# Sums of squares, copy slices and the last down block moved in a one-core decoder layer

### What is the reference?

```python
def rmsnorm(x, g):
    xf = x.astype(jnp.float32)
    y = xf * lax.rsqrt(jnp.mean(xf * xf, axis=-1, keepdims=True) + EPS)
    return (y * g.astype(jnp.float32)).astype(x.dtype)

def half_ffn(x, g, w_gate, w_up, w_down):
    h = rmsnorm(x, g)
    return x + 0.5 * ((jax.nn.silu(h @ w_gate) * (h @ w_up)) @ w_down)
...
        xp = half_ffn(xp, norm_ffn1[l], ffn1_w_gate[l], ffn1_w_up[l], ffn1_w_down[l])
...
        xp = xp + mp
...
        xp = half_ffn(xp, norm_ffn2[l], ffn2_w_gate[l], ffn2_w_up[l], ffn2_w_down[l])
...
    y_prompt = rmsnorm(xp, norm_final)
```

### What was edited?

The last nine units of the first FFN issue no slices; the others issue 1 and 2 in turn (before: 1, 1, 2). At the start of the second FFN each chunk's square is added to the sum one chunk later, from two buffers in turn, the product of the sums with ones stands after S1 (before: after g2; the order is g1, S1, g2), and VectorE's scaling step stands ahead of the split lo6(5). In the second FFN's down part the eviction uses a buffer of its own (gd), each chunk counts two steps, the last pair of the last phase is multiplied chunk by chunk, and ScalarE makes the squares and the scaled xg of the final norm, which VectorE made before.

```diff
@@ -173,8 +173,8 @@
     return 4
 
 
-def down_emptied(ph, dp):
-    return DC * ph + 2 * dp + 2
+def down_emptied(ph, d):
+    return 2 * (DC * ph + d) + 1
 
 
 def raw_count(n):
@@ -367,6 +367,8 @@
         h2l = at("h2l", A0 + 2 * DC * CHB, [P, DC, T], F32R)
         h2f = at("h2f", A0 + 2 * DC * CHB, [P, DC, T])
         s1 = at("s1", T0 + 4 * CHB, [P, 2, HT])
+        sq2 = [tmp[6], tmp[4]]
+        gd = at("gd", C0 + 1024 + 2 * CHB, [P, T])
         nrr = at("nrr", T0 + 5 * CHB, [P, T])
         s2 = at("s2", C0 + 1024, [P, 2, HT])
         s3 = at("s3", C0 + 1024 + CHB, [P, 2, HT])
@@ -827,7 +829,7 @@
             step = 0
             for u in range(U_F1, U_M3 - 1):
                 lo(u)
-                for _ in range(2 if u % 3 == 2 else 1):
+                for _ in range(0 if U_M1 - 9 <= u < U_M1 else 2 if u % 2 else 1):
                     sums_step(step)
                     step += 1
             assert counts == [16 * 4 * SLICES, 16 * 4 * SLICES], counts
@@ -1222,7 +1224,7 @@
                     act.activation(b12[:, c, :], xT[:, d, HT:T], ACT.Copy, scale=gain).then_inc(x2_done, 1)
                 else:
                     act.activation(b2f[:, :, c, :], two(xT[:, d, :]), ACT.Copy, scale=gain).then_inc(x2_done, 1)
-                act.activation((ssq if d == 0 else tmp[6])[:, :], xT[:, d, :], ACT.Square).then_inc(x2_done, 1)
+                act.activation((ssq if d == 0 else sq2[(d + 1) % 2])[:, :], xT[:, d, :], ACT.Square).then_inc(x2_done, 1)
                 act.wait_ge(x2_done, 2 * d + 1)
                 if d < 4:
                     act.activation(b1h[:, c, :], b1f[:, c, :], ACT.Copy)
@@ -1259,7 +1261,7 @@
                                 before = (ph, gr - 1) if gr else (ph - 1, F2_GROUPS[ph - 1] - 1)
                                 act.wait_ge(acc_free, F2_G0 + f2_emptied(*before, "u2"))
                             act.activation(s1[:, :, :], bank[:, 4:6, 0:HT], ACT.Copy).then_inc(s1_done, 1)
-                        if name == "g2" and gi == 0:
+                        if name == "S1" and gi == 0:
                             act.wait_ge(fms_ready, 1)
                             act.activation(nrr[:, :], nrr[:, :], ACT.Sqrt).then_inc(std_ready, 1)
                         if name == "S3":
@@ -1273,6 +1275,10 @@
                 for dp in range(DC // 2):
                     for q in range(2):
                         next_hi(f2_down(ph, dp, q))
+                    for d in range(2 * dp, 2 * dp + 2) if ph == 2 else ():
+                        act.wait_ge(down_ev, down_emptied(ph, d) + 1)
+                        act.activation((ssq if d == 0 else sq2[(d + 1) % 2])[:, :], xT[:, d, :], ACT.Square).then_inc(x2_done, 1)
+                        act.activation(xg[:, d, :], xT[:, d, :], ACT.Copy, scale=gn4[:, 3, d:d + 1]).then_inc(xg_ready, 1)
 
             act.wait_ge(fms_ready, 2)
             act.activation(st5[:, :], st5[:, :], ACT.Sqrt).then_inc(fstd_ready, 1)
@@ -1830,11 +1836,24 @@
                 tt(split6(wlo, n, k), raw6(n, k).rearrange("p k (e n) -> p e k n", e=2), split6(whi, n, k).bitcast(F32), ALU.subtract)\
                     .then_inc(lo6_done, 1)
 
+            def square_sum(d):
+
+                dve.wait_ge(x2_done, 2 * d + 2)
+                if d > 1:
+                    xs.wait()
+                ins = tt(ssq[:, :], ssq[:, :], sq2[(d + 1) % 2][:, :], ALU.add)
+                if d < DC - 1:
+                    xs.did(ins)
+                else:
+                    ins.then_inc(ssq_ready, 1)
+
             for d in range(DC):
                 g, c = group(U_M4 + d), d % 4
                 dve.wait_ge(grp_done, g + 1)
                 tt(two(xT[:, d, :]), acc(g), two(xT[:, d, :]), ALU.add).then_inc(acc_free, 1)
                 dve.wait_ge(acc_free, g + 1)
+                if d > 1:
+                    square_sum(d - 1)
                 dve.wait_ge(x2_done, 2 * d + 1)
                 if d < 4:
                     tt(t1[:, c, :], b1f[:, c, :], b12[:, c, :], ALU.subtract).then_inc(m_ready, 1)
@@ -1852,22 +1871,14 @@
                     tt(b2l[:, :, c, :], b2f[:, :, c, :], b2h[:, :, c, :].bitcast(F32), ALU.subtract).then_inc(xl_done, 1)
                     dve.wait_ge(xh_done, 2 * DC + 4 + 2 * c + 2)
                     tt(tl[:, :, c, :], tf[:, :, c, :], th[:, :, c, :].bitcast(F32), ALU.subtract).then_inc(xl_done, 1)
-                if d:
-                    dve.wait_ge(x2_done, 2 * d + 2)
-                    if d > 1:
-                        xs.wait()
-                    ins = tt(ssq[:, :], ssq[:, :], tmp[6][:, :], ALU.add)
-                    if d < DC - 1:
-                        xs.did(ins)
-                    else:
-                        ins.then_inc(ssq_ready, 1)
                 if d in (2, 3, 5, 6):
                     lo6(d - (2 if d < 4 else 3))
+            square_sum(DC - 1)
 
             lo6(4)
-            lo6(5)
             dve.wait_ge(fst_done, 1)
             ts(two(nrr[:, :]), bank[:, 2:4, 0:HT], 1.0 / D, EPS, ALU.mult, ALU.add).then_inc(fms_ready, 1)
+            lo6(5)
             low, high = slice(0, HT), slice(HT, T)
             A, B, C, E = (bank[:, k:k + 2, 0:HT] for k in (4, 6, 0, 2))
 
@@ -1884,6 +1895,17 @@
                 gi, c = f2_group(ph, gr), slice(2 * gr, 2 * gr + 2)
                 dve.wait_ge(hh_done, DFC + 2 * gi + (1 if half == low else 2))
                 tt(h2l[:, c, half], h2f[:, c, half], h2h[:, c, half].bitcast(F32), ALU.subtract).then_inc(hl_done, 1)
+
+            def last_sum(d):
+
+                dve.wait_ge(x2_done, 2 * DC + d + 1)
+                if d > 1:
+                    xs.wait()
+                ins = tt(ssq[:, :], ssq[:, :], sq2[(d + 1) % 2][:, :], ALU.add)
+                if d < DC - 1:
+                    xs.did(ins)
+                else:
+                    ins.then_inc(ssq_ready, 1)
 
             for ph in range(3):
                 for gr in range(F2_GROUPS[ph]):
@@ -1908,6 +1930,8 @@
                             if gr:
                                 h2_low(ph, gr - 1, high)
                         elif name == "g2":
+                            if ph and gr == 0:
+                                dve.wait_ge(down_ev, down_emptied(ph - 1, DC - 1) + 1)
                             tt(gs[:, :, low], A, scale_of(low), ALU.mult).then_inc(acc_free, 1)
                         elif name == "S3" and gi == 0:
                             dve.wait_ge(acc_free, F2_G0 + f2_emptied(ph, gr, "S2"))
@@ -1948,13 +1972,15 @@
                             dve.wait_ge(down_half, DC // 2 * ph + dp + 1)
                         else:
                             dve.wait_ge(grp_done, F2_G0 + n + 1)
-                        xs.wait()
-                        tt(two(tmp[6][:, :]), bank[:, k:k + 2, 0:HT], two(nrr[:, :]), ALU.mult).then_inc(down_ev, 1)
-                        dve.wait_ge(down_ev, DC * ph + d + 1)
-                        xs.did(tt(xT[:, d, :], xT[:, d, :], tmp[6][:, :], ALU.add))
-                        if ph == 2:
-                            xs.wait()
-                            prep(3, d)
+                        free = down_emptied(ph, d)
+                        if free > 1:
+                            dve.wait_ge(down_ev, free - 1)
+                        tt(two(gd[:, :]), bank[:, k:k + 2, 0:HT], two(nrr[:, :]), ALU.mult).then_inc(down_ev, 1)
+                        dve.wait_ge(down_ev, free)
+                        tt(xT[:, d, :], xT[:, d, :], gd[:, :], ALU.add).then_inc(down_ev, 1)
+                        if ph == 2 and d > 1:
+                            last_sum(d - 1)
+            last_sum(DC - 1)
 
             dve.wait_ge(fst_done, 2)
             ts(st5[:, :], bank[:, 2, 0:5], 1.0 / D, EPS, ALU.mult, ALU.add).then_inc(fms_ready, 1)
@@ -2436,7 +2462,7 @@
                     if gr:
                         pe.wait_ge(acc_free, F2_G0 + f2_emptied(ph, gr - 1, {"g1": "g2", "S2": "u2", "S1": "S4"}[name]))
                     else:
-                        pe.wait_ge(down_ev, down_emptied(ph - 1, 3 if name == "S1" else 2))
+                        pe.wait_ge(down_ev, down_emptied(ph - 1, 7 if name == "S1" else 5))
                 elif name in ("g1", "S2", "S1"):
                     pe.wait_ge(acc_free, group(U_M4 + {"g1": 5, "S2": 6, "S1": 7}[name]) + 1)
                 elif name == "g2":
@@ -2459,32 +2485,34 @@
             def down_pair(ph, dp):
 
                 k0, last = (4, 0)[dp % 2], F2_GROUPS[ph] - 1
-                for q in range(2):
+                by_chunk = ph == 2 and dp == DC // 2 - 1
+                for e, q in ((0, 0), (0, 1), (1, 0), (1, 1)) if by_chunk else ((0, 0), (1, 0), (0, 1), (1, 1)):
                     n, kq = f2_down(ph, dp, q), down_k(ph, q)
-                    lo6_wait(pe, n)
-                    if q == 0:
+                    if e == 0:
+                        lo6_wait(pe, n)
+                    if e == q == 0:
                         if dp < 2:
```

(32 more changed lines are left out.)

### What does the profiler show before the change?

How to read it: one execution, slowest core, us unless ns; L and a number is a source line. 1 busy time by engine, 2 the same in 40 slices (tenths; PEclk the granted TensorE clock), 3 DMA queues, 4 the chain that set the end, 5 groups by cost and what they waited for, 6 DMA issues and landing times.

```text
span 1378.0 us, 26792 instructions
## 1 busy us (share of the span) xinstructions
PE 1332.5 (97%) x11340; PEld 1276.3 (93%) x11340; DVE 735.3 (53%) x1137; ACT 558.2 (41%) x875; POOL 457.7 (33%) x305
## 2 busy tenths in 40 slices
PE   6999999999999998999999999999999999999997
PEld 5999899999999998999865569999999999999996
DVE  4777333340033375745667752222687746764775
ACT  5766622231122321222467754333555413442441
POOL 4430355665466654544035435444200000000000
PEclk9999999999999999999999999999999999999999
DMA  8631277895688898764444343323435534652521
GB/s 298 224 122 61 66 198 198 225 242 148 159 214 212 221 258 201 194 158 110 149 156 171 137 138 92 92 91 107 153 110 181 171 120 131 192 167 81 179 65 63
DMA packets 164183, 215.45 MB, mean 156 GB/s; under 512 B 7206, under 2 KB 153354, under 8 KB 161860
## 3 DMA queue, kind: packets, MB, share of 16 engines
q1 hardware_dynamic: 131852, 134.48, 31.0%
q0 software_dynamic: 32016, 79.70, 22.3%
q10 hardware_dynamic: 232, 0.09, 0.0%
HBM read 210.49 MB, written 54.09 MB: 192 GB/s over the span
## 4 chain that ended last, share of the span: by engine, by line
PE 86%; DVE 4%; DMA 3%; ACT 3%; issue 1%; POOL 1%; SPq 0%; ACTq 0%; DVEq 0%
PE bank L2108 47%; PE bank L2455 15%; PE bank L2477 9%; PE bank L2045 6%; PE bank L1970 4%; DMA raw<-w_mix_in 2%; DMA w<-w_cmpv 1%; PE bank L2234 1%; POOL sm L846 1%; PE bank L2261 1%; DVE tmp L1335 1%; ACT sm L1090 1%; PE bank L2307 1%; ACT XT1h L945 0%; PE bank L2292 0%
## 5 line engine op out<-in xcount | busy, mean ns | idle before, releaser
L742 POOL TENSOR_TENSOR wlo<-raw,whi 128x1024 fp32r<-128x1024 f32 (+3 forms) x121 | 294.3, 2434 | 357.1 <-ACT whi L902 356.8
L902 ACT ACTIVATE whi<-raw 128x1024 fp32r<-128x1024 f32 (+3 forms) x122 | 127.3, 1046 | 405.5 <-PE bank L2108 382.4
L2108 PE MATMUL bank<-xh,whi 128*128 128x260 f32 x1312 | 266.4, 284 | 4.5 <-DVE xl L1346 4.2
L2108 PE MATMUL bank<-xh,wlo 128*128 128x260 f32 x1312 | 265.1, 284 | 0.0
L2108 PE MATMUL bank<-xl,whi 128*128 128x260 f32 x1312 | 264.8, 283 | 0.0
L2108 PEld LDWEIGHTS bank<-xh,whi 128*128 128x128 f32 x1312 | 203.4, 189 | 5.6 <-DVE xl L1346 4.6
L2108 PEld LDWEIGHTS bank<-xh,wlo 128*128 128x128 f32 x1312 | 203.0, 189 | 0.0
L2108 PEld LDWEIGHTS bank<-xl,whi 128*128 128x128 f32 x1312 | 202.6, 189 | 0.0
L1209 ACT ACTIVATE whi<-raw 128x1024 fp32r<-128x1024 f32 (+1 forms) x101 | 101.4, 1033 | 77.5 <-PE bank L2477 59.6
L1830 DVE TENSOR_TENSOR wlo<-raw,whi 128x1024 fp32r<-128x1024 f32 (+1 forms) x101 | 120.1, 1198 | 20.0 <-ACT whi L1209 20.0
L1398 DVE TENSOR_TENSOR tmp<-bank,rr 128x520 f32<-128x520 f32 x44 | 30.8, 700 | 145.7 <-PE bank L2108 145.6
(11 more groups left out here) (422 smaller groups left out, 3060.6 us busy)
## 6 DMA issues: line engine op xcount, KB each, us to landing
raw<-weight_sum SPq DMA_DIRECT2D x44, 512.0 KB, 4.1
raw<-w_mix_in SPq DMA_DIRECT2D x17, 1024.0 KB, 5.6
weight_sum<-ffn_w_up POOLq DMA_DIRECT2D x33, 512.0 KB, 6.7
weight_sum<-ffn_w_gate POOLq DMA_DIRECT2D x33, 512.0 KB, 5.4
raw<-ffn_w_gate SPq DMA_DIRECT2D x11, 1024.0 KB, 7.2
raw<-ffn_w_up SPq DMA_DIRECT2D x11, 1024.0 KB, 7.5
weight_sum<-weight_sum POOLq DMA_DIRECT2D x22, 512.0 KB, 7.2
raw<-ffn_w_gate SPq DMA_DIRECT2D x22, 512.0 KB, 4.4
```

The source lines that it names most:

```text
L742: pool.tensor_tensor(tile(wlo, w, k, u), raw_tile(u), tile(whi, w, k, u).bitcast(F32), ALU.subtract)\
L902: act.activation(dst, src, ACT.Copy).then_inc(hi_done, 1)
L2108: ins = pe.matmul(acc(g)[:, h, :], w[:, u % WS, c, :], x[:, h * HT:(h + 1) * HT], start=(c == 0 and n == 0), stop=(c == k - 1 and n == 2))
```

### What were the times without the change?

| what | value |
|---|---|
| median of 3 runs | 1382.75 us (1381.34 to 1384.86) |
| profiled execution, its own time | 1380.04 us |
| its span | 1378.0 us |
| busy: PE (TensorE) / DVE (VectorE) / ACT (ScalarE) / POOL (GpSimd) | 97% / 53% / 41% / 33% |
| PE share of the chain that ended last | 86% |
| mean granted TensorE clock | 0.994 |
| DMA engines' share, 260 to 300 us / 480 to 505 us / 505 to 520 us | 0.93 / 0.98 / 0.79 |
| 495 to 535 us: queue of the loads (q1) / of the slices (q0), share of 16 engines | 41.9% / 36.4% |
| GpSimd's split of 128x1024 | 2.40 us |
| ScalarE's square of 128x520 | 0.63 us |

### Faster or slower?

Run time went down by 0.7%.

The changed kernel takes 1371.93 us (median of 6 runs, 1370.64 to 1373.5), the kernel before 1382.05 us (median of 6): the ratio is 0.993, with a 95% interval of 0.992 to 0.994.

A forecast was written before the change was run, and what follows sets the result against it. TensorE, busy 97% of the span, sets the pace; only its waits and the tail can shrink. 3.8 + 0.8 + 1.7 = 6.3 us gained, so 1376.5 us, range 1374.0 to 1379.5.

The forecast's parts named there:

- The step that failed: End of the first FFN: without slices w_mix_in's load lands near 519 us, shrinking TensorE's 4.2 us wait; 3.8 us gained.
- The second step that failed: Start of the second FFN: product moved into TensorE's idle time, VectorE's queue runs ahead, 3.0 us wait shrinks by 0.8 us.
- The tail: After the last down matmul: only the last chunk's steps remain, so statistics start about 1365.4 instead of 1367.06; 1.7 us gained.
- The rival: Earlier units, 260 to 300 us: slices at 1.5 per unit make weight loads late; about 1388 us; chance of slower 0.04.

### Why was the prediction right in its places and too small in its sum?

The forecast was 1376.5 us (1374.0 to 1379.5); measured were 1371.93 us, 10.1 us less than before instead of 6.3 us. Of the three places that the forecast named, it had the cause right at the first and too small a price, the cause wrong at the second, and both right at the third.

**The main cause, found but priced too low.** The time was lost at the end of the first FFN, where a load of w_mix_in (1 MB in two parts) landed late. It was issued at 502 us behind a 4.2 MB memory-to-memory copy (issued at 488 us) in the same queue, while GpSimd's slices used the DMA engines as well; it took 28.4 us, ScalarE's split waited for it until 530.8 us, and the norm of the last three chunks ran late behind that split; TensorE waited for it. Without slices in the last units of the first FFN no load there takes over 14.2 us, and TensorE's two waits for the norm (0.95 and 3.20 us) are gone. With the placing of the slices alone the kernel took 1375.69 us against 1381.9 us: 6.2 of the 10.1 us (0.9955, 0.9941 to 0.9968). With the copy left out and the slices where they were, it took 1376.42 us, 5.5 us less, and the waits were gone too. The Trainium skill, "DMA: Bandwidth & Descriptors" (Queues, rings and completion order), says that each DMA engine takes the descriptors of one queue's ring in order and goes round-robin between the queues; these runs agree: 28.4 us with copy and slices, at most 14.2 us with the copy alone, at most 7.4 us with the slices alone. In the packet records of the trace of before, the first 512 packets (of 512 bytes) of the loads of w_mix_in moved from 503.5 to 508.7 us and the next only from 513.4 us, as the copy's last ones ended (514.9 us); without the copy 1024 had moved by 506.5 us. No run puts the copy into another queue, so what its place in the queue costs, apart from its traffic, is not measured.

**The step that failed: 3.8 us for the end of the first FFN.** By the runs this place gave 6.2 us, by the interval 4.4 to 8.2 us. The forecast counted TensorE's idle rows, 4.15 us, less something for GpSimd's split; VectorE's add does take 2.78 us across a split, but TensorE shows no wait for it. What it left out is the pace behind the wait: a mean granted clock of 0.994 had been read as a clock that was full throughout. After standing 3.20 us TensorE was granted 0.50 of its clock from 551 to 553 us, 1.2 of 2.4 GHz: in the kernel before the ten matmuls behind the wait took 3.26 us, in the changed kernel 1.86 us. Idle rows and slow matmuls together are 4.15 + 1.4 = 5.55 us, and by the traces VectorE's step on the mixer norm's statistics moved from 553.48 to 547.94, 5.5 us. All five traces with both the copy and the old placing of the slices show the wait and the low clock there; none of the three others shows either. The Trainium skill, "TensorE: Matmul & The Clock Gate" (Part 1), has it so: "the default state is throttled, and activity releases the throttle". The trace of before agrees: 0.50 behind the wait, and 1.00 again from 555 us on, with TensorE busy all the while.

**The second step that failed, the start of the second FFN: 0.8 us forecast, 2.3 us measured, for another reason.** The forecast took the time at which the sums of squares are ready as given, so that TensorE's idle 1.41 us before g2 would stay and only a later wait of 3.0 us would shrink. The opposite came. The idle 1.41 us were a wait of g2 for ScalarE's copy of g1's result (done at 1014.67 us, g2 at 1014.78 us), which stands behind ScalarE's steps for the mixer's last chunk; the sums, ready at 1014.71 us, were not what it waited for. The later sums left VectorE's chain through the mixer's last chunks: its last eviction there came 0.2 us after the first product instead of 2.0 us after, ScalarE's copy came earlier with it, and the 1.41 us were gone even with the product left in its old place (1380.26 us against 1382.0 us). With the product moved as well, a wait of 0.6 us went too, and with this part alone the kernel took 1379.63 us against 1381.9 us. The interval of these runs, 0.3 to 2.8 us, would also hold the forecast 0.8 us; by the traces the stretch from the first product to the first down matmul fell from 87.0 to 84.7 us, 2.3 us. The 3.0 us wait stayed at 3.0 us: TensorE comes to it as much earlier as VectorE and ScalarE do.

**The tail: right.** Forecast were four steps from the last matmul to the statistics, at 1.7 us less. By the traces the time from the last down matmul to the end fell from 16.0 to 14.2 us, 1.8 us; with the tail alone changed the kernel took 1379.76 us against 1382.0 us, 2.2 us less (0.998, 0.997 to 0.999).

**The rival did not come.** The slices left for the earlier units come at 1.5 per unit, and that was to make weights late. TensorE shows no wait for one of the first FFN's weights after the change: from 260 to 300 us, where the DMA engines' share was 0.95 (0.93 before), it was busy throughout.

**What stays open.** Why the two traces differ by 6.8 us and the medians by 10.1 us is only partly shown. By the traces 5.5 us were gained up to the step on the mixer norm's statistics, 0.8 us at the start of the second FFN and 1.8 us behind it; but the mixer in between (from that step to the first product of the second FFN) took 455.3 us instead of 454.0 us. Over all eight traces it took 453.5 to 456.5 us, longest in the three kernels with the new tail; why is not known. The traced execution of after has a stretch at half clock behind the 3.0 us wait, which that of before has not: from the first product of the second FFN to its first down matmul it took 86.2 us, and 84.7 us in the trace of the kernel with only this part changed, which waits as long and keeps its clock. The mixer's 1.4 us and these 1.5 us bring the 6.8 us to 9.7 us. Which stretches fell to half clock in the executions without a trace is not known.

### What carries over to other kernels?

Follow the wait of the busiest engine back to its source, here from a norm over a split to a load, and then ask what stands ahead of that load in its own queue and beside it in the others: here it was enough to move the one or to leave out the other. Price a wait with the pace of the matmuls behind it as well, not by its idle time alone, since a wait of some 3 us can cost nearly half as much again (1.4 us behind the wait of 3.20 us here, though nothing behind a wait of 3.0 us in five of eight traces). When work leaves the chain of an off-path engine, look at its whole chain: the times that one takes as given further on may move with it.

### What was not expected of the hardware?

The same wait costs clock in one execution and none in another. Behind the 2.96 us wait at the second group's g2 the granted clock fell in the changed kernel's trace, and not in that of the kernel with only the start of the second FFN changed (windows behind the wait; the columns are the busy us, with the number of records, of PE, PEld, DVE, ACT and POOL, then the granted clock, the DMA engines' share and GB/s):

```profile
1034.00:1037.00 3.00, 3.00 (x17) 3.00 (x17) 2.89 (x4) 1.97 (x3) 0.00 (x0) 0.54 0.61 175
1037.00:1040.00 3.00, 3.00 (x25) 3.00 (x25) 2.52 (x3) 1.34 (x2) 0.00 (x0) 0.89 0.80 217
```

```profile
1037.00:1040.00 3.00, 2.95 (x25) 2.98 (x26) 2.79 (x4) 2.75 (x3) 0.00 (x0) 1.00 0.38 101
```

The first has 17 matmul records in 3 us, the last 25 at full clock. Of the other five kernels' traces two show the low clock there (the changed kernel with the slices put back; the kernel before with only the sums made later) and three don't, nor does that of the kernel before, though all wait 2.9 to 3.0 us. A second one: VectorE's square of 6.19 us before, an operation of 0.70 us when free, spanned two of GpSimd's splits that followed one another (535.00 and 538.02 us), and in the changed kernel an add that takes 0.70 us elsewhere took 2.78 us across one split (542.14 to 544.76 us). It looks as if a GpSimd that runs late and without pauses held VectorE up twice; no run here takes the splits away to show it.
